# Keeping the residual stream of a two-layer decoder trunk as rows of tokens

### What does this kernel compute?

```python
for l in range(DEPTH):
    mp = even_mixer(xp) if l % 2 == 0 else odd_mixer(xp)      # ends in @ w_out (1024 x 1024)
    xp = _layer_norm(ALPHA * xp + mp, ln_mix_g[l], ln_mix_b[l])
    hp = (silu(causal_dwconv3(xp @ w_gate)) * (xp @ w_up)) @ w_down
    xp = _layer_norm(ALPHA * xp + hp, ln_ffn_g[l], ln_ffn_b[l])

def _odd_mixer(x):
    z = x @ w_in
    g = z[..., :D_C] * sigmoid(z[..., D_C:])
    return silu(_layer_norm(causal_dwconv31(g), ln_g, ln_b)) @ w_out

def _layer_norm(x, g, b):
    mu = mean(x); var = mean((x - mu) ** 2)       # over the 1024 channels
    return (x - mu) * rsqrt(var + LN_EPS) * g + b
```

### What does the change do?

The residual stream lies as rows: nine tiles of 128 tokens x 1024 channels (X32R). A projection keeps 128 tokens still and streams the weights, 512 output channels at a time, so a token tile is two banks of 128x512. The residual sum, the row statistics (bn_stats on two halves of 512, bn_aggr), the epsilon, the reciprocal and the two operations that apply mean, gain, deviation and bias are on VectorE, the square root is on ScalarE. Gains and biases are loaded broadcast over 128 partitions (GBT, 1 MB), anew for each layer norm. The operand of the next matmuls (XB) is still channels-first: ScalarE casts the row tile to bf16, TensorE turns it with an identity (8 blocks of 128x128), ScalarE copies it out. x is loaded into the rows and y stored from them with no transposes. Token tiles of the FFN and the odd mixer are 2 x 512 in stage 0, and 384, 384, 272 in stage 1; FFN weight units are used in groups of 2, 1, 1, ... in place of 3, 2, 2, 2, 2. The layer norm inside the odd mixer stays as it was in kind, but both (or all three) of its token tiles are normalised ahead of the projection, and its bf16 buffers share space with the convolution's input. Some loads of the layer-0 mixer move, as buffers were laid out anew. At the half change the set-aside mixer output is loaded into XB during the down projection.

```diff
     def tiles_of(st):
-        return [(0, 344, 0), (344, 344, 1), (688, 336 + st * NS, 2)]
+        return [(0, 384, 0), (384, 384, 1), (768, 256 + NS, 2)] if st else [(0, 512, 0), (512, 512, 1)]
...
-    def pe_project(pe, st, which, l, block):
...
-    def dve_project(dve, st, which, l, done, wait_x, lnc=False):
...
+    def row_tags(st, which, l):
+        return [((st, which, l, i), i, c, n) for (i, c, n) in rows_of(st)]
+    def pe_turn(pe, tag, c, n):
+        for h in range(2):
+            pe.wait_ge(*S.xbt[tag, h])
+            bk = take_bank(pe, ("xtr", tag, h), "xb", (tag, h))
+            for j in range(4):
+                ins = pe.matmul(bk[:, j * n:(j + 1) * n], XBT[:n, h, j * 128:(j + 1) * 128], identb[:n, :n],
+                                start=True, stop=True)
+            ins.then_inc(*S.xtr(tag, h))
+    def act_cast(act, tag, i, n):
+        if i:
+            act.wait_ge(*S.xtr[tag[:3] + (i - 1,), 1])
+        elif XBT_BEFORE[tag[:3]]:
+            act.wait_ge(*S.xtr[XBT_BEFORE[tag[:3]], 1])
+        act.wait_ge(*S.aff[tag])
+        for h in range(2):
+            act.copy(XBT[:n, h, :], X32R[i][:n, h * 512:(h + 1) * 512]).then_inc(*S.xbt(tag, h))
+    def act_turn(act, tag, c, n):
+        for h in range(2):
+            act.wait_ge(*S.xtr[tag, h])
+            act.copy(XB[:, 4 * h:4 * h + 4, c:c + n], bank(("xtr", tag, h))[:, 0:4 * n].rearrange("p (a b) -> p a b", a=4)
+                     ).then_inc(*S.xb(tag, h))
+    def act_root(act, tag, i, n):
+        bn = RBN[i % 2]
+        act.wait_ge(*S.reps[tag])
+        act.activation(bn[:n, 15:16], bn[:n, 14:15], AF.Sqrt).then_inc(*S.rsd(tag))
+    def dve_row_stats(dve, tag, i, n, src, wait_x):
+        bn = RBN[i % 2]
+        x = X32R[i]
+        if i >= 2:
+            dve.wait_ge(*S.aff[tag[:3] + (i - 2,)])
+        wait_x(i)
+        for h in range(2):
+            f = slice(512 * h, 512 * h + 512)
+            dve.wait_ge(*S.proj[tag, h])
+            dve.scalar_tensor_tensor(x[:n, f], src(i)[:n, f], ALPHA, bank(("p", tag, h))[:n, :], ALU.mult, ALU.add
+                                     ).then_inc(*S.res(tag, h))
+        for h in range(2):
+            dve.wait_ge(*S.res[tag, h])
+            dve.bn_stats(bn[:n, 6 * h:6 * h + 6], x[:n, 512 * h:512 * h + 512]).then_inc(*S.rst(tag, h))
+        dve.wait_ge(*S.rst[tag, 1])
+        dve.bn_aggr(bn[:n, 12:14], bn[:n, 0:12]).then_inc(*S.rmv(tag))
+        dve.wait_ge(*S.rmv[tag])
+        dve.tensor_scalar(bn[:n, 14:15], bn[:n, 13:14], 0.0, LN_EPS, ALU.max, ALU.add).then_inc(*S.reps(tag))
+    def dve_row_norm(dve, tag, i, n):
+        bn = RBN[i % 2]
+        x = X32R[i][:n, :]
+        dve.wait_ge(*S.rsd[tag])
+        dve.reciprocal(bn[:n, 16:17], bn[:n, 15:16]).then_inc(*S.rrs(tag))
+        if i == 0:
+            dve.wait_ge(*S.gbt[tag[:3]])
+        dve.scalar_tensor_tensor(x, x, bn[:n, 12:13], GBT[:n, 0, :], ALU.subtract, ALU.mult).then_inc(*S.rgain(tag))
+        dve.wait_ge(*S.rgain[tag])
+        dve.wait_ge(*S.rrs[tag])
+        dve.scalar_tensor_tensor(x, x, bn[:n, 16:17], GBT[:n, 1, :], ALU.mult, ALU.add).then_inc(*S.aff(tag))
+    def lag(which):
+        return 2 if which == "mix" else 1
+    def pe_project(pe, st, which, l, half, before=None):
+        tags = row_tags(st, which, l)
+        for tag, i, c, n in tags:
+            if before:
+                before(i)
+            for h in range(2):
+                bk = take_bank(pe, ("p", tag, h), "res", (tag, h))
+                half(bk[:n, :], h, i, c, n).then_inc(*S.proj(tag, h))
+            if (which, l) != ("ffn", 1) and i >= lag(which):
+                pe_turn(pe, *[(t, c2, n2) for t, _, c2, n2 in tags][i - lag(which)])
+    def late_rows(st, which, l):
+        tags = row_tags(st, which, l)[-lag(which):]
+        return {2 * j + 1: t for j, t in enumerate(tags)}
+    def pe_late(pe, st, which, l, r):
+        if r in late_rows(st, which, l):
+            tag, i, c, n = late_rows(st, which, l)[r]
+            pe_turn(pe, tag, c, n)
+    def act_late(act, st, which, l, r):
+        late = late_rows(st, which, l)
+        if r in late:
+            tag, i, c, n = late[r]
+            act_turn(act, tag, c, n)
+            if r + 2 in late:
+                tag, i, c, n = late[r + 2]
+                act_cast(act, tag, i, n)
+    def dve_project(dve, st, which, l, src, wait_x):
+        tags = row_tags(st, which, l)
+        skew = lag(which) - 1
+        for tag, i, c, n in tags:
+            dve_row_stats(dve, tag, i, n, src, wait_x)
+            if i >= skew:
+                t2, i2, _, n2 = tags[i - skew]
+                dve_row_norm(dve, t2, i2, n2)
+        for tag, i, c, n in tags[len(tags) - skew:]:
+            dve_row_norm(dve, tag, i, n)
+    def act_project(act, st, which, l, before=None):
+        tags = row_tags(st, which, l)
+        skew = lag(which) - 1
+        turned = (which, l) != ("ffn", 1)
+        for tag, i, c, n in tags:
+            if before:
+                before(i)
+            if turned and skew == 0 and i >= 1:
+                t2, i2, c2, n2 = tags[i - 1]
+                act_turn(act, t2, c2, n2)
+            act_root(act, tag, i, n)
+            if turned and i >= skew:
+                t2, i2, c2, n2 = tags[i - skew]
+                act_cast(act, t2, i2, n2)
+            if turned and skew and i >= 2:
+                t2, i2, c2, n2 = tags[i - 2]
+                act_turn(act, t2, c2, n2)
...
+    def wide_half(pe, st, l, wkey, src, wait_k):
+        def half(bk, h, i, c, n):
+            si = WR.of.get((wkey, h), 0)
+            wv = slots[si].rearrange("p (k n) -> p k n", k=8)
+            if i == 0:
+                pe.wait_ge(*S["w%d" % si][wkey, h])
             for k in range(8):
-                dve_hat(dve, tag, n, k, X32[:, k, c0:c0 + n])
-                if k % 4 == 3:
-                    for j in range(k - 3, k + 1):
-                        dve_fin(dve, tag, n, j)
-
-
-    LATE_FFN = {0: (0, 1), 1: (2,), 2: (3,), 3: (4,), 4: (5,), 5: (6, 7)}
-    LATE_ODD = {0: (0, 1), 1: (2, 3), 2: (4, 5), 3: (6, 7)}
-
-    def dve_late_hat(dve, st, which, l, blocks):
-        tag, c0, n, ti = stage_tiles(st, which, l)[-1]
-        for k in blocks:
-            dve_hat(dve, tag, n, k, X32[:, k, c0:c0 + n])
-
-    def dve_late_fin(dve, st, which, l, k):
-        tag, c0, n, ti = stage_tiles(st, which, l)[-1]
-        dve_fin(dve, tag, n, k)
-
-    def act_late_xb(act, st, which, l, blocks):
-        tag, c0, n, ti = stage_tiles(st, which, l)[-1]
-        for k in blocks:
-            act_xb(act, tag, n, k)
-
-    def act_project(act, st, which, l, lnc=False):
...
-    def wide_block(pe, st, l, wkey, src, wait_k):
...
-                ins = pe.matmul(bk, wv[:, k, (m % 4) * 128:(m % 4 + 1) * 128], src[:, k, c0:c0 + n], start=k == 0,
-                                stop=k == 7)
...
+                if h == 0:
+                    wait_k(k, i, c, n)
+                ins = pe.matmul(bk, src[:, k, c:c + n], wv[:, k, :], start=k == 0, stop=k == 7)
+            return ins
+        return half
...
-    UGROUPS = [[0, 1, 2], [3, 4], [5, 6], [7, 8], [9, 10]]
+    UGROUPS = [[0, 1], [2], [3], [4], [5], [6], [7], [8], [9], [10]]
...
+        def half(bk, h, i, c, n):
             for k in range(NH):
-                if m == 0:
-                    pe.wait_ge(*S.hid[st, l, k, ti])
-                ins = pe.matmul(bk, WDN[:, m, k * 128:(k + 1) * 128], HID[:, k, c0:c0 + n], start=k == 0,
+                if i == 0 and h == 0 and k % 2 == 0:
+                    pe.wait_ge(*S["wdn%d" % (k // 2)][st, l])
+                if h == 0:
+                    for c0, m, ti in tiles_of(st):
+                        if c0 <= c < c0 + m and c0 == c:
+                            pe.wait_ge(*S.hid[st, l, k, ti])
+                ins = pe.matmul(bk, HID[:, k, c:c + n], WDN[:, k, h * 512:(h + 1) * 512], start=k == 0,
...
+    LN_ROW = {("mix", 0): 0, ("ffn", 0): 1, ("mix", 1): 2, ("ffn", 1): 3}
+    def sp_gain(sp, ln, before):
+        if before:
+            sp.wait_ge(*S.aff[before + (ROW_LAST[before[0]],)])
+        sp.dma_start(out=GBT.rearrange("p a b -> p (a b)"), in_=D["lngb"][LN_ROW[ln[1:]]]).then_inc(*S.gbt.dma(ln))
+    def sp_load_x(sp, st, i):
+        src, rows, c = x_rows(st)[i]
+        sp.dma_start(out=(X32R[i] if st else XROWS[i])[:rows, :], in_=src).then_inc(*S["xrow%d" % i].dma(st))
+    def sp_store_y(sp, st, i):
+        out, rows, c = y_rows(st)[i]
+        sp.wait_ge(*S.aff[(st, "ffn", 1, i)])
+        sp.dma_start(out=out, in_=X32R[i][:rows, :]).then_inc(*S["ystored%d" % i].dma(st))
+    def sp_half_change(sp):
+        sp_load_x(sp, 1, 8)
+        sp.wait_ge(*S.up_mm[0, 1, NH - 1, LT0])
+        sp.dma_start(out=XB, in_=YMD).then_inc(*S.ym_in.dma(0))
+        for i in range(8):
+            sp_store_y(sp, 0, i)
+            if i == 7:
+                sp_gain(sp, (1, "mix", 0), (0, "ffn", 1))
+            if i:
+                sp.wait_ge(*S["ystored%d" % (i - 1)][0])
```

(65 more changed lines are left out.)

398 lines of the change are left out of this document (121 added, 277 removed).

### What did one profiled run look like?

How to read it: one execution, slowest core, us unless ns; L and a number is a source line. 1 busy time by engine, 2 the same in 40 slices (tenths; PEclk the granted TensorE clock), 3 DMA queues, 4 the chain that set the end, 5 groups by cost and what they waited for, 6 DMA issues and landing times.

```text
span 2024.7 us, 37186 instructions; the slowest of 8 cores (1965.1 to 2024.7 us)
## 1 busy us (share of the span) xinstructions
PE 1629.9 (80%) x11285; PEld 1046.8 (52%) x11285; DVE 1180.9 (58%) x2539; ACT 1006.7 (50%) x2511; POOL 66.6 (3%) x169
## 2 busy tenths in 40 slices
PE   3446765788999987668999977999888877996995
PEld 2324434555656654335666654666555433664664
DVE  7857176168653552587663548776264468764445
ACT  4332523476654432677663266665352377764433
POOL 2000000000010000000000000000000000000000
PEclk9777886699999999899999988999999887998998
DMA  8200212322566038222474142369606712347902
GB/s 152 31 12 1 32 30 45 99 50 44 94 109 118 1 65 187 48 42 44 77 141 86 48 169 45 64 127 106 77 1 151 162 54 44 62 70 73 85 5 85
DMA packets 55433, 148.51 MB, mean 73 GB/s; under 512 B 23611, under 2 KB 23739, under 8 KB 46825
## 3 DMA queue, kind: packets, MB, share of 16 engines
q0 software_dynamic: 16160, 93.89, 28.3%
q1 hardware_dynamic: 39081, 52.24, 11.3%
HBM read 223.47 MB, written 18.07 MB: 119 GB/s over the span
## 4 chain that ended last, share of the span: by engine, by line
PE 53%; DVE 19%; DMA 14%; issue 7%; ACT 4%; SPq 2%; DVEq 1%; ACTq 0%; POOLq 0%
PE bank L940 15%; PE bank L921 11%; PE bank L926 11%; DMA arena<-w_gu 8%; DVE arena L740 3%; DMA gsd<-arena 2%; PE bank L868 2%; DMA arena<-gsd 2%; DVE arena L742 2%; DVE arena L1967 2%; PE bank L1173 2%; PE bank L1149 1%; PE bank L1154 1%; DVE arena L793 1%; DVE arena L760 1%
## 5 line engine op out<-in xcount | busy, mean ns | idle before, releaser
L921 PE MATMUL bank<-arena 128*128 128x344 bf16 (+2 forms) x2112 | 358.0, 313 | 45.7 <-DMA arena<-w_gu 42.1
L926 PE MATMUL bank<-arena 128*128 128x344 bf16 (+2 forms) x2112 | 356.8, 312 | 11.3 <-DVE arena L1008 11.1
L940 PE MATMUL bank<-arena 128*128 128x344 bf16 (+2 forms) x2112 | 324.2, 310 | 10.1 <-issue 10.1
L921 PEld LDWEIGHTS bank<-arena 128*128 128x128 bf16 x2112 | 207.5, 99 | 155.4 <-issue 51.9
L926 PEld LDWEIGHTS bank<-arena 128*128 128x128 bf16 x2112 | 208.2, 99 | 117.9 <-issue 13.5
L940 PEld LDWEIGHTS bank<-arena 128*128 128x128 bf16 x2112 | 207.1, 98 | 112.4 <-issue 10.6
L1017 DVE SCALAR_TENSOR_TENSOR arena<-arena 128x344 f32<-128x344 f32 (+1 forms) x264 | 151.4, 573 | 181.4 <-ACT arena L984 181.2
L793 DVE SCALAR_TENSOR_TENSOR arena<-arena,bank 128x344 f32<-128x344 f32 (+2 forms) x192 | 97.3, 510 | 248.7 <-PE bank L940 204.5
L979 ACT COPY arena<-bank 128x344 f32<-128x344 f32 (+1 forms) x264 | 117.1, 444 | 234.8 <-PE bank L921 234.7
L708 ACT CAST arena<-arena 128x344 bf16<-128x344 f32 (+2 forms) x192 | 90.5, 472 | 238.0 <-DVE arena L793 226.5
L868 PE MATMUL bank<-arena 128*128 128x344 bf16 (+2 forms) x768 | 145.8, 334 | 36.4 <-ACT arena L1197 24.0
(11 more groups left out here) (242 smaller groups left out, 1908.4 us busy)
## 6 DMA issues: line engine op xcount, KB each, us to landing
arena<-w_gu POOLq DMA_DIRECT2D x44, 1024.0 KB, 10.0
arena<-w_dn POOLq DMA_DIRECT2D x32, 704.0 KB, 19.1
arena<-gsd SPq DMA_DIRECT2D x48, 263.0 KB, 11.2
arena<-xp SPq DMA_DIRECT2D x16, 512.0 KB, 12.1
arena<-w_inc POOLq DMA_DIRECT2D x8, 1024.0 KB, 21.9
yp<-arena SPq DMA_DIRECT2D x16, 512.0 KB, 3.4
gsd<-arena SPq DMA_DIRECT2D x16, 263.5 KB, 10.9
arena<-gsd SPq DMA_DIRECT2D x16, 262.8 KB, 12.4
```

The costliest lines, as they stand in the source:

```text
L921: ins = pe.matmul(gb[:, :n], sv[:, k, j * 128:(j + 1) * 128], XB[:, k, c0:c0 + n], start=k == 0, stop=k == 7)
L926: ins = pe.matmul(ub[:, :n], sv[:, k, 256 + j * 128:256 + (j + 1) * 128], XB[:, k, c0:c0 + n], start=k == 0, stop=k == 7)
L940: ins = pe.matmul(bk, WDN[:, m, k * 128:(k + 1) * 128], HID[:, k, c0:c0 + n], start=k == 0, stop=k == NH - 1)
```

### How long did it take before?

| | before |
|---|---|
| time, median of 3 runs | 2025.19 us (2018.03 to 2027.26) |
| span of the profiled execution's slowest core (core 5) | 2024.7 us (cores 1965.1 to 2024.7) |
| PE (TensorE matmul) busy | 1629.9 us, 80% |
| DVE (VectorE) busy | 1180.9 us, 58% |
| ACT (ScalarE) busy | 1006.7 us, 50% |
| share of the chain that ended last | PE 53%, DVE 19%, DMA 14%, issue 7%, ACT 4% |
| mean granted TensorE clock, core 5 | 0.907 of full speed |

### What was expected?

Two limits alternate: TensorE in the down projections, VectorE in the short projections, with TensorE behind VectorE's last normalisation and transposes at half change and end. Terms sum to about -85 us, giving 1940 us, range 1905 to 1980.

### Faster or slower?

New time over old: 0.9426, so faster.

The kernel after takes 1911.24 us (median of 4 runs) where the kernel before takes 2023.66 us (median of 4): a ratio of 0.9426, 95% interval 0.9366 to 0.9487, so some 112 us or 5.7% less. The profiled execution spans 1909.0 us on its slowest core and 1882.9 us on its fastest.

What follows compares the result with a forecast made beforehand.

Steps and rivals of the forecast that it cites:

- the boundaries: Half change, end and first x transposes: TensorE no longer behind last normalisation and transposes; -25, -23 and -9 us.
- The first x transposes: Start of the kernel: transposes of x on TensorE go away, -9 us.
- The net at the half change: Last down block to output projection: 34 us go, projection unchanged, late layer-norm gains cost perhaps 8; -25 us.
- the 42 us of waiting for gate/up weights should halve: Gate/up stages: weights free one unit at a time, so waits for them halve, -20 us.
- three terms of the forecast: Gate/up stages: halved weight waits -20 us, fewer matmuls in half one -8, FFN starts not delayed by normalisation -10.
- Fewer matmuls in half one, 8 us: Half one: fewer matmuls were to save 8 us.
- Late normalisation no longer delays the FFN starts, 10 us: FFN starts: no longer held up by late normalisation, -10 us.
- The down projections: Four down projections: from 86 us each to 82, 75, 93 and 84, -10 us over four.
- VectorE's price of a row tile: Short projections: four 512-wide, two 1024-wide and three tiny operations, 5.8 us a token tile, nine tiles 52 us.
- The feared serial chain of 8 to 9 us per tile: Short projections bound by VectorE's dependent operations, conv normalisation exposed (4 times 25 us): 2040 us; slower given 0.07.
- What was to work against it, 20 us: Broadcast gain loads beside weight loads, conv statistics waiting for all staging writes, conv normalisation done ahead: +20 us together.
- The suspect named: Odd mixer: conv statistics start waits for all the staging writes, one of three costs put at +20 us together.

### Why was the prediction right, and where its sizes were off?

The forecast was 1940 us, 85 us less than before; the time is 1911 us, 112 less. It was right in direction, within its range, and in its largest term, the boundaries. Several other sizes were off, and some of the errors cancelled.

The main cause of the gain is the boundaries. With rows, x and y go through no transposes, and TensorE no longer stands behind the normalisation of a wide last tile. At the half change the gap of 34 us on TensorE is gone, of which the output projection behind it gives 10.3 us back: net 24 us, 25 were forecast. At the end 33.6 us became 8.0: 26 us, 23 forecast. The first x transposes were put at 9, and the stretch up to the first output projection became 11.2 us shorter (that term was not tested alone). Together some 60 of the 95 us that the mean core gained. With the turning of y alone put back, the stages took 28.7 us more: 7.7 us of transposes ahead of the output projection, 12.7 in that projection because x and the gains of the layer norm were loaded later, and 8.3 at the end. So these costs are real and not hidden behind VectorE. The share of the x transposes (9.3 us of TensorE at the half change) and of the wait behind the last normalisation (15.0 us there) is read from the trace of before; no run puts them back.

The net at the half change came out by luck. The forecast had the projection itself unchanged and 8 us lost on gains that arrive late. VectorE waited 0.2 to 2.2 us for them. But the stretch from the first matmul of the projection to the first gate matmul grew by 10.3 us. The forecast counted nine row tiles at VectorE's pace, 52 us, for the whole of it. It left out that VectorE takes up the first tile 5.9 us late, and that 10.5 us of turning and of loading cached states follow behind the projection's last matmul, as they did before (10.2).

A mis-sized step is "the 42 us of waiting for gate/up weights should halve". They vanished: 1.1 us of waiting is left on the slowest core. With the FFN weights freed one unit at a time in the kernel before, and nothing else changed, no wait for these weights is left and the four gate/up stages lose 24 us on the mean of four cores, of 31 that the whole change took from them there. The loss had fallen on the slowest core above all (42 us against 9 to 19 on the other seven), half of it because a single load took 30 us in place of 10. It is the only one of 352 such loads in the profile of before, and no load in the other seven profiles took over 22 us. The time is that of the slowest core, and in these profiles it gained 116 us where the mean gained 95; the 21 us between them are about the wait behind this one load (21.3 us). How often a run meets such a load isn't known. The mean core lost 32.5 us in the gate/up stages, less than the 38 that three terms of the forecast put there together; the slowest cores, one against the other, lost 58. By an estimate from the lengths of the matmuls, a load has 28 us of slack when units are used one at a time, and when they are used in twos 14 us with two wide token tiles and 9 us with three. That 28 us would hide most of a load of 30 us wasn't seen, since no run with small groups met one.

"Fewer matmuls in half one, 8 us" was too small: with three token tiles in place of two put back in half one, the gate/up stages took 6 us more and the odd mixer with its output projection 11 us. And the weights used in threes and twos again, in the kernel with wide tiles, cost nothing in half one and 16 us in half two, so tile width and grouping cover the same waits and their sum is less than their parts. The Trainium skill, in "TensorE: Matmul & The Clock Gate", section "Back-to-back issue gap", gives a gap of columns/2.4 plus 2.5 ns at full clock between isolated matmuls. The trace agrees, with 1.17 us for 8 matmuls of 344 columns (146 ns) and 1.73 us for 8 of 512 (216 ns). The same section's 131 ns for sustained matmuls of 512 columns isn't seen in this kernel: the measurement decides, and it says 216.

"Late normalisation no longer delays the FFN starts, 10 us" was too much. With weights freed one unit at a time in both, the gate/up stages of the kernel with rows are 9.8 us shorter in half one and 3.0 us longer in half two than those of the kernel before. The wide tiles are 6 of the 9.8, so about 1 us is left for late normalisation and all else.

The down projections: 10 us forecast, 16.5 measured (5.7, 6.6, 0 and 4.1 by stage). What they take now was forecast closely in sum, 334 us against 335, with 3 us too much for the first and 4 too little for the last. What they took before was not: 86 us was put for each, and they took 84.8, 82.6, 92.2 and 92.2, longer in half two with its sample tokens. The price of a matmul, 0.21 us for 512 columns, was read from 22 matmuls taken as 344 columns wide and 3.13 us long; they are 336 wide and took 3.15 us. Measured were 0.216 us.

VectorE's price of a row tile, 5.8 us forecast, was 6.1 measured. It sets the pace of the short projections, so the other three gained or lost little: +5.3, -6.3 and +3.6 us. The feared serial chain of 8 to 9 us per tile, which would have made the kernel slower, didn't come. One VectorE operation, SCALAR_TENSOR_TENSOR in float32 from and to SBUF, took 484 ns on 256 columns, 619 on 384, 751 on 512 and 1284 on 1024 (kernel after, core 2). That is 1.04 ns a column and some 217 ns in every instruction. The Trainium skill, in "VectorE: DVE Perf Modes", section "The TRN2 errata — SBUF-src ops pay a fixed extra latency per instruction", states a fixed extra cost of each VectorE instruction that reads from SBUF. The trace agrees in kind: a fixed part is there, so twice the width costs less than twice the time, and fewer, wider operations pay.

What was to work against it, 20 us, was three terms. The two stretches of convolution with the statistics grew by 20 us on the mean core, as much as was put; but in the rest of the odd mixer the kernel gained 9 us, so that the mixer grew by 11.4 in all (4.1 and 7.3). The suspect named, a start of the statistics that waits for all the staging writes, was right: with the wait for the staging writes of the last four channel blocks moved behind the statistics, the stretches concerned lost 11.9 us and the kernel about 10. Of the eight us left, 7 lie between the last statistics matmul and the projection, where the second suspect is, the normalisation done ahead; no run takes that apart. The loads of the gains cost next to nothing: VectorE waited 1.7 us in all for the 8 MB of broadcast gains on the slowest core.

### What carries over to other kernels?

A boundary between two stages costs what its last tile costs: lay the data so that the last tile is small, needs no layout change, and the next stage's first matmuls don't depend on it. Where weight buffers rotate, free them one unit at a time, and work out from the token tiles how much slack a load has: by estimate, 14 us were enough here for loads of 10 us, and 9 us weren't. The time is that of the slowest core, so a single late transfer on one core counts in full. A wait that guards several buffers should be split by which buffer is written when.

### What did the runs show of the hardware?

A token tile of 16 costs what one of 128 does. On TensorE, 28 matmuls with 16 stationary columns and 512 moving took 6.21 us, 222 ns each, beside 216 ns with 128 stationary columns; on VectorE a 16x512 residual sum took 0.68 us, a 128x512 one 0.69 us.

Transposes of float32 by matmul kept up a steady pace: 64 of 128x128 took 7.70 us, 120 ns each, at a granted clock of 1.00 (the kernel with y turned, core 1).

One load of 1 MB of weights took three times its usual time, 30.0 us in place of 10; it is one of 352 in the profile of before. In the stretch from 1837 to 1877 us of core 5 of that kernel the view of the DMA queues shows the busy share of the DMA engines and the rate, slice by slice (1 us each), and the load:

```profile
DMA  9996100000004909996342499994492050769899
GB/s 163 180 155 141 33 0 0 0 0 0 0 0 16 82 0 33 25 25 16 8 16 8 16 41 49 41 25 8 8 25 8 0 25 0 82 98 213 170 216 203
...
arena<-w_gu POOLq DMA_DIRECT2D x1, 1024.0 KB, 30.0
```

The load was issued at 1846.74, with five loads of w_dn right behind it; ahead of it no load had been under way since 1842.1. For 2 us nothing was moved, and in the 22 slices behind them mostly less than 50 GB/s, though the queue had work and the engines counted as busy in many of these slices. What held them isn't shown by any run here.
